# Hybrid encoder step: the attention half of the output projection, cut into token halves and moved into the tick schedule

### What is the reference?

```python
z = rmsnorm(x, norm_mix) @ w_in                  # q, k, v, indexer, u, gv
a = dsa_attend(q, qi, wi, ..., topk)             # attention half, 512 wide
bmix = gelu(u) * spatial(rmsnorm(gelu(gv)))      # gating half, 512 wide
x = x + concatenate([a, bmix], axis=-1) @ w_out  # w_out: 1024 x 1024
x = x + sq_relu_ffn(rmsnorm(x, norm_ffn), w_ff1, w_ff2)   # 1024 -> 4096 -> 1024
```

### What was edited?

The attention half of w_out joins the gating half in one list of 32 pieces, each a block j and a token half, run by the ticks from 140 to 203. First come the 16 gating pieces as before, then the attention pieces of the first token half for all eight j, with the last tile's attention steps between their matmuls (the first token half holds no column of that tile), then those of the second token half. All pieces use two PSUM banks in turn, and a piece waits until the sum of the last but one has been added to x. `feed` of block j and the splits of the first four feed-forward slots follow the second-half pieces in the tick tables of ScalarE and VectorE. The feed-forward's units are renumbered from 0, so their PSUM pairs turn: unit u uses pair (u + 1) mod 4, and the last unit of a layer now ends in the pair that the next layer's projections fill first.

```diff
+    WOUT = [(1, j, half) for j in range(KT) for half in range(2)] + [(0, j, half) for half in range(2) for j in range(KT)]
+    NWO = len(WOUT)
...
-    G_END = G_WB + 2 * NWB
-    G_LAST = G_END + 40
+    G_LAST = G_WB + 2 * NWO
...
-    for w in range(NWB):
-        at(DVE_AT, G_WB + 2 * w + 2, "wb_add", w)
+    for w, (_, j, half) in enumerate(WOUT):
+        at(DVE_AT, G_WB + 2 * w + 2, "wo_add", w)
+        if w >= NWO - KT:
+            at(ACT_AT, G_WB + 2 * w + 3, "feed", j)
+            at(DVE_AT, G_WB + 2 * w + 4, "feed", j)
+            if j % 2:
+                at(ACT_AT, G_WB + 2 * w + 4, "split", S_FFN + j // 2)
+                at(DVE_AT, G_WB + 2 * w + 5, "split", S_FFN + j // 2)
...
             if n < S_FFN:
-                return unit_done, UNITS * l + 2 * (n - S_WA) + 2
-            return unit_done, UNITS * l + n - S_FFN + KT + 1
+                return wo_done, NWO * l + 3 * KT + 2 * (n - S_WA) + 2
+            return unit_done, UNITS * l + n - S_FFN + 1
...
             def feed(j, stage):
                 base = KT * stage
                 if stage % 2:
-                    act.wait_ge(y_read, KT * (GROUPS + 1) * (stage // 2) + j + 1)
+                    act.wait_ge(wo_added, NWO * (stage // 2 + 1) - KT + j + 1)
...
-                for j in range(KT):
-                    feed(j, 2 * l + 1)
-                    if j % 2:
-                        split_hi(N0 + S_FFN + j // 2)
...
-                for j in range(KT):
-                    dve.wait_ge(unit_done, UNITS * l + j + 1)
-                    b = 2 * (j % 4)
-                    for half in range(2):
-                        last = v.tensor_tensor(x[:, j, HALVES[half]], x[:, j, HALVES[half]], bank[b + half][:, 0:HALF], ALU.add)
-                    last.then_inc(y_read, 1)
-                    if j:
-                        feed(j - 1, KT * (2 * l + 1), 2 * l + 1)
-                    if j % 2:
-                        split_lo(N0 + S_FFN + j // 2)
-                feed(KT - 1, KT * (2 * l + 1), 2 * l + 1)
...
+                def wo_tick(g):
                     w, part = divmod(g - G_WB, 2)
...
+                    h, j, half = WOUT[w]
+                    if part == 0:
+                        if w == 0:
+                            pe.wait_ge(gate_lo, NT * (l + 1))
+                        if (h, j) == (0, 0):
+
+                            pe.wait_ge(last_free, N7 * l + (N7 if half else turn("o_tr", NT - 2) + 1))
+                        if w < 2:
+                            pe.wait_ge(proj_evac, NU * l + NU - 1 + w)
+                        else:
+                            pe.wait_ge(wo_added, NWO * l + w - 1)
+                    wh, wl = (b.rearrange("p (k n) -> p k n", k=KH)[:, :, (j % 2) * P:(j % 2 + 1) * P]
+                              for b in slot((S_OUT if h else S_WA) + j // 2))
...
-                            pe.wait_ge(*unit_read(UNITS * l - 4 + t // 2))
+
+                            pe.wait_ge(*unit_read(UNITS * l - (1, 4, 3)[t // 2]))
...
+                    b0 = 2 * ((u + 1) % 4)
...
                     elif u == 0:
-                        pe.wait_ge(wb_added, NWB * (l + 1))
-
-                        pe.wait_ge(last_free, N7 * (l + 1))
+                        pe.wait_ge(wo_added, NWO * (l + 1))
```

More of the change, by code:

```diff
@@ L66, in hybrid_encoder_program @@
     S_FFN = S_WA + 4
-    UNITS = KT + 2 * KT * GROUPS
+    UNITS = 2 * KT * GROUPS
     SLOTS = S_FFN + 2 * KT * GROUPS
@@ L86, in hybrid_encoder_program @@
     NB = NU - NT
-    NWB = 4 * 4
+    WOUT = [(1, j, half) for j in range(KT) for half in range(2)] + [(0, j, half) for half in range(2) for j in range(KT)]
+    NWO = len(WOUT)
     def cols(t):
@@ L93, in hybrid_encoder_program @@
     G_Q, G_WB = 4 * (POS[(Q0, 0)] - NT), 4 * NB
-    G_END = G_WB + 2 * NWB
-    G_LAST = G_END + 40
+    G_LAST = G_WB + 2 * NWO
+    G_TAIL = G_LAST - 2 * KT
     PE_AT, ACT_AT, DVE_AT, POOL_AT = ({} for _ in range(4))
@@ L320, in hybrid_encoder_program @@
         pv_done, spT_ready = sem("pv_done"), sem("spT_ready")
-        wb_done, wb_added = sem("wb_done"), sem("wb_added")
+        wo_done, wo_added = sem("wo_done"), sem("wo_added")
         ssb_done, ssb_read = sem("ssb_done"), sem("ssb_read")
@@ L343, in slot_free @@
             if n < S_WA:
-                return wb_done, NWB * l + 4 * (n - S_OUT + 1)
+                return wo_done, NWO * l + 4 * (n - S_OUT + 1)
             if n < S_FFN:
-                return unit_done, UNITS * l + 2 * (n - S_WA) + 2
-            return unit_done, UNITS * l + n - S_FFN + KT + 1
+                return wo_done, NWO * l + 3 * KT + 2 * (n - S_WA) + 2
+            return unit_done, UNITS * l + n - S_FFN + 1
         def unit_read(u):
             l, u = u // UNITS, u % UNITS
[L352 to L356, removed]
+            g, f = divmod(u, 2 * KT)
+            if f < KT:
+                return f1_relu, FT * l + KT * g + f + 1
+            return y_read, KT * GROUPS * l + KT * g + f - KT + 1
         def raw_use(n):
@@ L705, in _ @@
                     evac(t)
-                for tick in range(G_LAST):
+                for tick in range(G_LAST + 8):
                     for kind, i in ACT_AT.get(tick, ()):
@@ L727, in _ @@
                             p_copy(i)
+                        elif kind == "feed":
+                            feed(i, 2 * l + 1)
                         else:
                             o_high(i)
-                for j in range(KT):
-                    feed(j, 2 * l + 1)
-                    if j % 2:
-                        split_hi(N0 + S_FFN + j // 2)
-                for u in range(KT, UNITS):
-                    g, f = divmod(u - KT, 2 * KT)
+                for u in range(UNITS):
+                    g, f = divmod(u, 2 * KT)
                     if f < KT:
@@ L742, in _ @@
                         for half in range(2):
-                            last = s.activation(rl2[:, f % 2, HALVES[half]], bank[2 * (u % 4) + half][:, 0:HALF], ACT.Relu)
+                            last = s.activation(rl2[:, f % 2, HALVES[half]], bank[2 * ((u + 1) % 4) + half][:, 0:HALF], ACT.Relu)
                         last.then_inc(f1_relu, 1)
@@ L749, in _ @@
                     if l < DEPTH - 1 or u < UNITS - NSLOT:
-                        split_hi(N0 + S_FFN + u - KT + NSLOT)
+                        split_hi(N0 + S_FFN + u + NSLOT)
             act.wait_ge(ms_ready, DEPTH + 1)
@@ L967, in o_copy, with wo_add @@
                                     .broadcast_to([rows, NH, HD]), ALU.mult).then_inc(o_ready, 1)
-                def wb_add(w):
-                    j, half = divmod(w, 2)
-                    dve.wait_ge(wb_done, NWB * l + w + 1)
+                def wo_add(w):
+                    _, j, half = WOUT[w]
+                    dve.wait_ge(wo_done, NWO * l + w + 1)
                     v.tensor_tensor(x[:, j, HALVES[half]], x[:, j, HALVES[half]], bank[(NB + w) % 2][:, 0:HALF], ALU.add)\
-                        .then_inc(wb_added, 1)
+                        .then_inc(wo_added, 1)
                 row_mean(l)
@@ L1018, in _ @@
                             budget -= 700
+                        elif kind == "feed":
+                            feed(i, KT * (2 * l + 1), 2 * l + 1)
+                            budget -= 700
                         else:
-                            wb_add(i)
+                            wo_add(i)
                             budget -= 450
@@ L1026, in _ @@
                         budget -= cost
-                for j in range(KT):
-                    dve.wait_ge(unit_done, UNITS * l + j + 1)
-                    b = 2 * (j % 4)
-                    for half in range(2):
-                        last = v.tensor_tensor(x[:, j, HALVES[half]], x[:, j, HALVES[half]], bank[b + half][:, 0:HALF], ALU.add)
-                    last.then_inc(y_read, 1)
-                    if j:
-                        feed(j - 1, KT * (2 * l + 1), 2 * l + 1)
-                    if j % 2:
-                        split_lo(N0 + S_FFN + j // 2)
-                feed(KT - 1, KT * (2 * l + 1), 2 * l + 1)
-                for u in range(KT, UNITS):
-                    g, f = divmod(u - KT, 2 * KT)
-                    b = 2 * (u % 4)
+                for u in range(UNITS):
+                    g, f = divmod(u, 2 * KT)
+                    b = 2 * ((u + 1) % 4)
                     if f < KT:
@@ L1056, in _ @@
                         last.then_inc(y_read, 1)
-                        dve.wait_ge(y_read, KT * (GROUPS + 1) * l + KT * (g + 1) + j + 1)
+                        dve.wait_ge(y_read, KT * (GROUPS * l + g) + j + 1)
                         v.tensor_tensor(x[:, j, :], x[:, j, :], yb[:, j % 2, :], ALU.add).then_inc(x_ready, 1)
@@ L1063, in _ @@
                     if l < DEPTH - 1 or u < UNITS - NSLOT:
-                        split_lo(N0 + S_FFN + u - KT + NSLOT)
-                    if u == KT + 1:
+                        split_lo(N0 + S_FFN + u + NSLOT)
+                    if u == 1:
```

(38 more changed lines are left out.)

### Where does the old version spend its time?

How to read it: one execution, slowest core, us unless ns; L and a number is a source line. 1 busy time by engine, 2 the same in 40 slices (tenths; PEclk the granted TensorE clock), 3 DMA queues, 4 the chain that set the end, 5 groups by cost and what they waited for, 6 DMA issues and landing times.

```text
span 1390.0 us, 24195 instructions
## 1 busy us (share of the span) xinstructions
PE 1348.2 (97%) x10369; PEld 1309.2 (94%) x10369; DVE 723.6 (52%) x1290; ACT 493.2 (35%) x856; POOL 116.4 (8%) x163
## 2 busy tenths in 40 slices
PE   5999999899999999999999999989999999999997
PEld 4989988899999999999998998889999999999997
DVE  5379864374444434344636887436544443444453
ACT  6353355343123123133335526434321321412322
POOL 4201200120000000000221031003000000000011
PEclk8999999999999999999999999999999999999999
DMA  6113121122323222232331321112232323232221
GB/s 195 33 60 85 32 71 37 32 76 79 89 76 92 77 84 83 83 86 77 82 102 31 85 62 36 57 31 62 81 87 76 91 76 88 80 87 81 77 61 68
DMA packets 169258, 102.48 MB, mean 74 GB/s; under 512 B 6920, under 2 KB 167616, under 8 KB 169152
## 3 DMA queue, kind: packets, MB, share of 16 engines
q1 hardware_dynamic: 169152, 100.94, 25.3%
HBM read 96.98 MB, written 3.95 MB: 73 GB/s over the span
## 4 chain that ended last, share of the span: by engine, by line
PE 88%; DVE 9%; ACT 2%; issue 1%; DMA 0%; POOL 0%; SPq 0%; ACTq 0%
PE pair L1367 60%; PE pair L1119 11%; PE pair L1146 4%; PE pair L1287 3%; DVE score L870 2%; DVE m L868 2%; DVE ring_lo L772 2%; PE pair L1253 2%; PE pair L1193 1%; PE pair L1266 1%; PE pair L1212 1%; DVE xl L777 1%; PE pair L1218 1%; PE pair L1312 1%; ACT ring_hi L573 1%; DVE x L1032 1%
## 5 line engine op out<-in xcount | busy, mean ns | idle before, releaser
L573 ACT ACTIVATE ring_hi<-ring_raw 128x1024 fp32r<-128x1024 f32 x176 | 184.0, 1050 | 249.9 <-PE pair L1367 248.7
L1367 PE MATMUL pair<-vh,ring_hi 128*128 128x288 f32 x1152 | 249.9, 299 | 3.0 <-DVE vl L920 3.0
L772 DVE TENSOR_TENSOR ring_lo<-ring_raw,ring_hi 128x1024 fp32r<-128x1024 f32 x176 | 227.9, 1299 | 47.6 <-ACT ring_hi L573 40.2
L1367 PE MATMUL pair<-vl,ring_hi 128*128 128x288 f32 x1152 | 249.3, 298 | 0.0
L1367 PE MATMUL pair<-vh,ring_lo 128*128 128x288 f32 x1152 | 249.2, 298 | 0.0
L1367 PE MATMUL pair<-xh,ring_hi 128*128 128x288 f32 x1024 | 220.8, 297 | 2.4 <-DVE xl L777 2.4
L1367 PE MATMUL pair<-xl,ring_hi 128*128 128x288 f32 x1024 | 220.2, 296 | 0.0
L1367 PE MATMUL pair<-xh,ring_lo 128*128 128x288 f32 x1024 | 220.1, 296 | 0.0
L1119 PE MATMUL pair<-ring_hi,xh 128*128 128x256 f32 (+1 forms) x640 | 188.4, 294 | 10.5 <-DVE xl L777 10.5
L1367 PEld LDWEIGHTS pair<-vh,ring_hi 128*128 128x128 f32 x1152 | 186.6, 190 | 3.6 <-issue 3.6
L1367 PEld LDWEIGHTS pair<-vl,ring_hi 128*128 128x128 f32 x1152 | 186.6, 190 | 0.0
(11 more groups left out here) (182 smaller groups left out, 1555.3 us busy)
## 6 DMA issues: line engine op xcount, KB each, us to landing
ring_raw<-in_w_ff SPq DMA_DIRECT2D x128, 512.0 KB, 4.0
ring_raw<-in_w_in SPq DMA_DIRECT2D x32, 512.0 KB, 3.9
ring_raw<-in_w_out SPq DMA_DIRECT2D x16, 512.0 KB, 3.4
late<-in_x_prompt SPq DMA_DIRECT2D x4, 512.0 KB, 5.4
out_y_prompt<-late SPq DMA_DIRECT2D x4, 512.0 KB, 2.9
w_sp<-in_w_spatial SPq DMA_DIRECT2D x2, 512.0 KB, 4.4
gate_bc<-in_gate_norm SPq DMA_DIRECT2D x2, 256.0 KB, 4.9
out_k_prompt<-z SPq DMA_DIRECT2D x2, 256.0 KB, 4.5
```

The costliest lines, as they stand in the source:

```text
L573: s.activation(ring_hi[:, n % NSLOT, :], ring_raw[:, n % NRAW, :], ACT.Copy).then_inc(hi_ready, 1)
L772: v.tensor_tensor(ring_lo[:, n % NSLOT, :], ring_raw[:, n % NRAW, :], ring_hi[:, n % NSLOT, :].bitcast(F32), ALU.subtract).then_inc(lo_rea ...
L1367: last = mm(bank[2 * (u % 4) + half][:, 0:HALF], w[:, k, :], a[:, k, HALVES[half]], start=k == 0 and m == 0, stop=k == nk - 1 and m == 2)
```

### How long did it take before?

| | |
|---|---|
| time, median of 3 runs | 1394.25 us (1392.78 to 1394.46) |
| profiled execution, its own time | 1391.85 us |
| its span | 1390.0 us |
| TensorE matmul busy | 1348.2 us, 97% |
| VectorE busy | 723.6 us, 52% |
| ScalarE busy | 493.2 us, 35% |
| GpSimd busy | 116.4 us, 8% |
| mean granted TensorE clock | 0.989 |

### What did the forecast say?

TensorE was taken as nearly always busy, with feeding the feed-forward squeezed. Per layer 8.7 us lost against 7.8 won plus 1.5 for the clock, 4.8 in all, and 0.8 once gave +5.6: 1399.5 us, range 1389 to 1406.

### Did it help?

Run time went up by 0.75%.

The changed kernel took 1404.02 us (median of 4 runs, 1402.77 to 1405.41) against 1394.35 us before (median of 4, the three of the table above and one more): 1.0075 times as long, 95% interval 1.006 to 1.009, some 9.7 us slower. Its profiled execution took 1405.41 us, span 1403.6 us. In that execution the first input landed later, so everything up to the attention tail lies 2.27 us further on: the same full gating piece starts at 247.23 us, at 244.96 us before.

A forecast was written before the change was run, and what follows sets the result against it.

The forecast's parts named there:

- The forecast's sum: Whole kernel: +2.4 us a layer, 4.8 in all, plus about 0.8 once in layer two, making +5.6 us.
- the forecast one: Attention tail and feed-forward start: filling TensorE's tail wins 7.8 us a layer, slower feeding of the feed-forward loses 8.7.
- filling the tail wins 7.8 us a layer: Last tile's attention tail: first-half pieces could return TensorE's idle time, clock loss and xl wait, 7.8 us a layer.
- 5.8 us a cycle: Feeding the feed-forward beside second-half pieces: add, xh, xl for two blocks and one split estimated at 5.8 us.
- a forecast of 8.7: Before the feed-forward: about 21.5 us until the last add, TensorE needs 12.8, so 8.7 us lost a layer.
- the clock will probably fall again; of its cost I count 1.5 us: Feed-forward's start: with TensorE only 55% busy the clock probably falls; 1.5 of the earlier 2.59 us counted a layer.
- 0.8 us once at the second layer's start: Layer two's first projection must wait until VectorE has read the last unit's bank: about 0.8 us once.
- the forecast's sign: Whole kernel: slower, given chance 0.56, against 0.26 faster and 0.18 the same.
- balance of +2.4 a layer: Per layer: 8.7 us lost against 7.8 won, +0.9, and with 1.5 for the clock +2.4 us.

### Why was the prediction right, and which terms were mis-sized?

The forecast's sum was 5.6 us slower (the time put down, 1399.5 us, is 5.25 above 1394.25), with 1389 to 1406 us as its range; it came out 9.7 us slower. The mechanism was the forecast one: what TensorE wins in the last tile's tail is given back, and more, in front of the feed-forward. Instants are of the first layer unless said otherwise; the changed kernel's profiled execution runs 2.27 us late from its start, and that is taken off where the two kernels are compared.

- **The main cause.** The feed-forward now starts when a serial chain over VectorE and ScalarE ends, and that chain starts too late. Each block of the feed-forward's input needs an add, then `xh`, then `xl`, and every second block a weight split. With token half after token half, no block is complete until nine of the sixteen attention pieces are done; before, the first was complete after an eighth of this work. From the ninth piece on, TensorE needs 3.2 us for two blocks, and the chain 6.26 us. The eighth add ended at 293.85 us in the first layer, and the feed-forward, whose first unit waits for all eight adds, started at 293.95. That the chain's end sets this start was shown from three sides. With three of its four splits put behind it, and no other edit, the feed-forward started 4.41 us sooner and the kernel took 0.9993 of the time before the change instead of 1.0075. With GpSimd's adds, which stretch two of the chain's instructions, cut to 32 of their 576 columns, the start came 4.74 us sooner and the time was 0.9991. With another order of pieces, so that the first block was complete three pieces earlier, the start came 3.09 us sooner and the time was 1.0022.

- **What no run tried.** The chain lies open because nothing of the feed-forward runs beside it, and one wait has a part in that. Before, the first unit waited block by block: it began on block 0 at 288.58 us, had seven of its eight blocks done, and waited 1.19 us for the last `xl`. Now it waits for all eight adds before its first matmul, although the pieces write banks 0 and 1 and this unit banks 2 and 3. Six of the eight blocks' `xl` were done at 289.26 us (288.44 + 0.82), TensorE was through with the last piece at 289.50, and it idled 4.45 us. At full speed (396.80 / 2976 = 0.133 us a matmul) 33 of the unit's 48 would fit into that time, so the estimate is that a wait for each block's `xl` alone could return up to some 4 us a layer. How much of the loss is the chain's pace and how much the place of this wait stays open.

- **Not the two PSUM banks.** The list of waits shows 7.4 us, in both layers together, in which pieces wait for VectorE's adds. With a bank for each of the last eight pieces these waits went, TensorE waited 10.24 us in one stretch instead, and the time stayed (1.0071). A wait that names an engine may be only the place where slack is spent.

- **The step "filling the tail wins 7.8 us a layer" held.** In the changed kernel TensorE is busy for all of 250 to 276 us at full clock. The eight second-half pieces could have ended at 283.8 us (the first add of them starts at 272.55, at a piece's end, and seven pieces of 1.6 us follow); less the 2.27 us of shift that is 281.5. Before, the feed-forward's first 96 matmuls ended at 302.99, so at full clock and without a wait they would have begun at 290.2. So about 8.7 us were there to win.

- **The step "5.8 us a cycle" (add, xh, xl and one split for two blocks) was too small: 6.26 us.** The estimate names no GpSimd, whose adds hold VectorE up; the split of 2.30 us that its trace rows show at 285.57 us before the change already began inside two GpSimd adds (283.20 to 286.78 us). A split took 1.67 us and the `xl` behind it 1.95 us, where they take 1.23 and 0.82 us with GpSimd's adds cut short. Three cycles at 0.46 us more make 1.4 us a layer. From the possible end at 283.8 to the start at 293.95 us, 10.2 us were lost, against a forecast of 8.7.

- **The step "the clock will probably fall again; of its cost I count 1.5 us" was right in kind and too small.** The clock did fall, and the first 96 feed-forward matmuls took 15.17 us where 12.80 is their full-speed time: 2.37 us a layer. With idle matmuls in TensorE's waits they took 13.03, the feed-forward started no sooner, and the kernel took 1.0033 instead of 1.0075.

- **The step "0.8 us once at the second layer's start" held:** TensorE waits 0.96 us there. VectorE's two half products of the last unit run from 706.93 to 707.75 us, and the projection starts at 707.85. The 84 matmuls then take 10.15 us, 0.24 more than before.

The sum: 8.7 won, 10.2 lost in the chain and 2.37 to the clock make +3.9 a layer, as measured between the same points of the two traces (+3.86). Twice that and 0.96 + 0.24 make 8.9 us of the 9.7. So the forecast's sign rested on the right terms, but its balance of +2.4 a layer was a difference of larger ones: the chain was 1.5 us and the clock 0.9 us short, and a win 0.9 us larger made up for part of it.

The two profiled executions differ by more than the medians, 13.56 us. Besides the 8.9 and the 2.27 of the late start they hold two differences. In the changed kernel 24 projection matmuls of the second layer took 4.41 us instead of 2.89, at a granted clock of 0.66 in that stretch, after TensorE had been busy 3.70 us of 5, as it had been in the same place before the change (3.69 of 5), where the clock stayed. Why it fell in the one and not in the other stays open; it fell there in five of the six profiled executions of the changed kernel and its variants (4.18 to 4.42 us), not in the one with idle matmuls, and the kernel before has a single trace. And the last products and transposes took 9.03 us instead of 7.37, the stretch behind them 0.8 us less. Whether either difference belongs to the change is not shown.

### What carries over to other kernels?

Filling a hole in TensorE is worth only what the consumer behind it can start earlier: follow the order in which finished blocks come out, and compare the serial chain that takes them over (here 6.26 us for two blocks) with the matmuls left to hide it (3.2 us). An order that finishes everything at the end turns a hidden chain into an exposed one; starting it earlier (1.0022 here), or moving work that nobody needs yet out of it (here three weight splits, 0.9993), gives back part or all of the loss. Look also at the consumer's first wait: one for everything, where each block could be waited for by itself, leaves the whole chain in the open (not tried here). To tell a cause from a place where slack shows, take the wait away: if it moves on unchanged, it was slack.

### What did the hardware show that was not expected?

Here a VectorE instruction with two SBUF inputs that started while GpSimd added was not slowed in proportion; it lasted until GpSimd was done and then most of its own length more. GpSimd's adds of the changed kernel, from its timeline:

```profile
276.51 1.49 POOL L481 TENSOR_TENSOR ssacc<-ssacc,late 128x576 f32<-128x576 f32 x1 [1.31 <-ACT late L595]
278.70 1.63 POOL L481 TENSOR_TENSOR ssacc<-ssacc,late 128x576 f32<-128x576 f32 x1 [0.71 <-ACT late L595]
```

The first ends at 278.00 us, and the split that began at 277.42 ends at 279.09, 1.09 later (it takes 1.23 without GpSimd's adds). The second ends at 280.33, and the `xl` that began at 279.00 ends at 280.95, 0.62 later (it takes 0.82). An `xl` that began before GpSimd's add (275.89, 0.82 us) was not touched, and neither was the add to x that began inside it (276.62, 0.45 us), one of whose inputs lies in PSUM. The Trainium skill, "SBUF — State Buffer", section "Who interferes with whom", says that a VectorE instruction with two SBUF inputs contends with a GpSimd instruction that reads SBUF, and that the one that issues first holds the shared ports while the other blocks. The rows agree, except that the delayed instructions end 0.14 and 0.20 us less than their whole length after GpSimd's. With GpSimd's adds cut to 32 of 576 columns the two instructions fell to 1.23 and 0.82 us, which shows its adds as the cause of the stretch.

The granted clock fell in the changed kernel after one wait of 2.38 us. TensorE had run without a pause until 278.99 us; it came back at 281.37, and from 281.79 to 284.91 us its matmuls began 0.24 us apart instead of 0.13, the level of 1.2 GHz instead of 2.4 (0.74 is the mean of 282 to 288 us). At 293.95 us, after waits of 1.32 and 4.45 us, it came back on the lower level again. With GpSimd's adds cut short the waits between the pieces were at most 0.8 us and one of 2.9 us stood before the feed-forward; the clock stayed at 1.00 in this layer, and the first 96 matmuls took 13.04 us, nearly the full-speed 12.80. So it held here over a longer wait than the one after which it fell there. Matmuls that do no work, put into the waits, took the kernel from 1.0075 to 1.0033; they can pay for themselves where a wait cannot be removed, but here removing the wait returned more.
